# One encoder layer on eight cores: the residual stream with channels on partitions, layer norm sums by token ranges, attention weights in three blocks, and the halo kept

### What is the reference?

```python
def _trunk_layer(x, c, k_cache, v_cache, conv_cache, ...):
    mod = silu(c) @ w_ada + b_ada
    sh1, sc1, gt1, sh2, sc2, gt2 = split(mod, 6)
    h = _rmsnorm(x, norm1_g) * (1 + sc1) + sh1
    q, k, v, glu_in, gates = split(h @ w_in)        # 1024, 256, 256, 2048, 2048 columns
    g_a, g_b = split(sigmoid(gates), 2)
    att = sliding_window(q, k, v)   # chunks of 64 queries, own chunk and 128 keys before it, a sink per head
    z = a * sigmoid(g)                                       # glu_in = [a | g]
    y = depthwise_conv(z, width=31) + dw_b
    y = _layernorm(y, ln_g, ln_b); y = y * sigmoid(y)
    x = x + gt1 * ((g_a * (att @ w_attn_out) + g_b * (y @ w_conv_out)) @ w_out)
    h2 = _rmsnorm(x, norm2_g) * (1 + sc2) + sh2
    gate, up = split(h2 @ w_ffn_up, 2)
    x = x + gt2 * ((silu(gate) * up) @ w_ffn_down)           # D_FF = 2816
    return x     # the result is _rmsnorm(x, final_g), beside new k, v and conv caches
```

### What was edited?

x and y now have channels on partitions, three blocks of 384 tokens per pass, and are laid out so by the host. A norm sums squares over channels by seven additions and a matmul with ones for each quarter of the block; the row of reciprocal roots is stored to DRAM and read back to all partitions. Gains, gates and biases then are per-partition scalars. Output and down projection take the weights as the stationary side. Layer norm sums take four ranges of 288 tokens on 32 partitions each, over all eight channel chunks, and their moments take the same way over DRAM. Attention weights lie in three blocks of 128 per head pair, and their copy from PSUM is three instructions. Keys, values and 32 GLU columns of the halo are kept from pass 0 for pass 1. New keys, GLU rows and caches are stored and loaded with channels on partitions.

```diff
+        self.xt = din("xt", [6, 128, 8 * 384])
+        self.xh = din("xh", [128, 8 * 128])
...
+        self.x0 = [cut(51264 + 12288 * i, [8, 384], F32) for i in range(3)] + [cut(88128, [8, 128], F32)]
+        self.sqx = [cut(92224 + 12288 * i, [8, 384], F32) for i in range(2)]
+        self.x1 = [cut(92264 + 12288 * i, [8, 384], F32) for i in range(2)]
...
-        self.pnb = [cut(41008 + 2048 * i, [4, 256], BF16) for i in range(3)]
-        self.PTs = [cut(47152 + 2048 * i, [2, 4, 128], BF16) for i in range(2)]
+        self.pnb = [cut(41008 + 1536 * i, [4, 192], BF16) for i in range(3)]
+        self.pnh = [cut(41008 + 1536 * i, [2, 384], BF16) for i in range(3)]
+        self.PTs = [cut(47152 + 2048 * i, [4, 2, 128], BF16) for i in range(2)]
         self.smst = cut(51248, [3, 12], F32)
...
-            order = x(1, 2, 3) + n(1, 2, 3) + x(0)
-            order += q(0, 0) + n(0) + x(4) + q(1, 0) + x(5) + n(4) + k(0) + x(6) + n(5) + v(0, 1) + x(7) + n(6) + v(2, 3) + n(7)
-            order += q(0, 1) + x(8) + q(1, 1) + x(9) + n(8) + k(1) + n(9) + [("constants", 0, 0)] + v(4, 5, 6, 7)
-            order += q(0, 2) + q(1, 2) + [("taps", 0, 0)] + k(2) + [("taps", 1, 0)] + v(8, 9)
+            order = one("x", 0) + one("x", HALO) + one("mod", 0) + one("mod", 1) + one("u", 0) + one("u", HALO) + one("m", 0) + one("m", HALO)
+            order += one("x", 1) + one("mod", 2) + one("u", 1) + one("m", 1) + one("mod", 3) + one("mods") + one("h", 0)
+            order += q(0, 0) + one("h", 1) + one("x", 2) + q(0, 1) + one("u", 2) + one("h", HALO) + q(1, 0) + one("m", 2) + one("h", 2)
+            order += q(1, 1) + k(0) + one("constants") + v(0, 1, 2, 3) + q(0, 2) + q(1, 2)
+            order += one("taps", 0) + k(1) + v(4, 5, 6) + one("taps", 1) + k(2) + v(7, 8, 9)
         else:
-            order = [i for h in range(2) for bi in range(3) for i in q(h, bi)] + [i for bi in range(3) for i in k(bi)]
-            order += v(0, 1, 2, 3) + [("taps", 0, 0)] + v(4, 5, 6) + [("taps", 1, 0)] + v(7, 8, 9)
-        return order + [("kn", t, 0) for t in self.new_key_tiles(s)]
+            order = q(0, 0) + one("u", 2) + q(0, 1) + one("y", 0) + q(0, 2) + one("y", 1) + [i for bi in range(3) for i in q(1, bi)]
+            order += [i for bi in range(3) for i in k(bi)] + v(1, 2, 3) + one("taps", 0) + v(4, 5, 6) + one("taps", 1) + v(7, 8, 9)
...
+    def down_turns(self):
+
+        return [(ch, bi, 4 * ch + k) for ch in range(2) for bi in range(3) for k in range(4)]
...
+    def down_units(self, s):
+
+
+        at = {}
+        add = lambda turn, *what: at.setdefault(turn, []).append(what)
+        for bi, first in enumerate((0, 4, 13) if s == 0 else ()):
+            u = ("n1", 1, bi)
+            for c in range(8):
+                add(first + c // 2, "square", u, c)
+            add(first + 5, "unit", u)
+            for c in range(8):
+                add(first + 7 + c // 2, "norm", u, c)
+        for bi in range(2):
+            add(16 + 4 * bi, "unit", ("nf", s, bi))
+            for c in range(8):
+                add(17 + 4 * bi + c // 4, "final", ("nf", s, bi), c)
+        return at
+
...
+        at = {9: [("unit", ("n2", s, 0))], 17: [("unit", ("n2", s, 1))], 24: [("unit", ("n2", s, 2))]}
+        for bi in range(3):
+            for c in range(8):
+                turn = 12 + 8 * bi + c // 2 if bi < 2 else 26 + c // 4
+                at.setdefault(turn, []).append(("norm", ("n2", s, bi), c))
+        return at
...
+    def pe_unit(self, u, bank):
         nc, pe = self.nc, self.pe
-        done = self.sig("pe_norm1")
-        pe.wait_ge(self.sig("d_identb"), 0)
-        pe.wait_ge(self.sig("dve_norm1"), ("xn", s, t))
-        ps = self.claim(self.ring(5, 3), ("xt", s, t), self.sig(other(t) + "_norm1")).bitcast(BF16)
-        xn = self.normalised(s, t)
-        for c in range(8):
-            m = nc.tensor.transpose(out=ps[:, c * 128:(c + 1) * 128], in_=xn[:, c * 128:(c + 1) * 128], identity=self.identb[:, :])
-        m.then_inc(done.sem, done.count(("xt", s, t)))
+        done = self.sig("pe_unit")
+        pe.wait_ge(self.sig("dve_pro"), "onesf")
+        pe.wait_ge(self.sig("dve_sum" if u[:2] == ("n1", 0) else "pool_sum"), ("sum", u, 7))
+        ps = self.claim(bank, u, self.sig("act_unit"))
+        w = self.width(u) // 4
+        for r in range(4):
+            m = nc.tensor.matmul(ps[32 * r:32 * r + 32, 0:w], lhsT=self.onesf[:, :], rhs=self.sums(u)[:, w * r:w * r + w], start=True, stop=True,
+                                 tile_position=(0, 32 * r))
+        m.then_inc(done.sem, done.count(u))
...
-            pn = self.pnb[n % 3]
-            for half in range(2):
-                for k in range(4):
-                    c0 = 128 * (4 * half + k)
-                    m = nc.tensor.transpose(out=ps[:, c0:c0 + 128], in_=pn[:, k, 128 * half:128 * half + 128], identity=self.identb[:, :])
+            pn = self.pnh[n % 3]
+            for place, (third, h) in enumerate(((0, 0), (0, 1), (2, 0), (2, 1), (1, 0), (1, 1))):
+                m = nc.tensor.transpose(out=ps[:, 128 * place:128 * place + 128], in_=pn[:, h, 128 * third:128 * third + 128],
+                                        identity=self.identb[:, :])
...
+        if half == 0:
+            self.claim(6, ("lsum", s), self.sig("act_ln"))
+            self.claim(7, ("lsqs", s), self.sig("dve_ln"))
+        sums, squares = self.banks[6], self.banks[7]
+        for c in range(4 * half, 4 * half + 4):
+            pe.wait_ge(self.sig("act_conv"), ("u", s, c))
+            for by in ("act_sq", "dve_sq", "pool_sq"):
+                pe.wait_ge(self.sig(by), (s, c))
+            for ps, x in ((sums, self.uT[:, c, :]), (squares, self.ysq[c % 4])):
+                for r in range(4):
+                    m = nc.tensor.matmul(ps[32 * r:32 * r + 32, 0:LN_W], lhsT=self.onesb[:, :], rhs=x[:, LN_W * r:LN_W * r + LN_W], start=(c == 0),
+                                         stop=(c == 7), tile_position=(0, 32 * r))
+        m.then_inc(done.sem, done.count((s, half)))
...
+        for turn, (bi, c) in enumerate(self.out_turns()):
+            name = f"wo{c // 4}"
+            v = self.weight(s, name)
+            key = ("wo", s, turn)
+            pe.wait_ge(self.sig("pool_gate"), (s, 7, bi))
             ps = self.claim(self.ring(0, 6), key, self.sig("dve_out"))
+            n0, n1 = NB[bi]
+            c0 = (c % 4) * 128
             for kc in range(8):
-                m = nc.tensor.matmul(ps[:, :], lhsT=self.M[:, kc, 128 * t:128 * t + 128], rhs=v[:, kc, :], start=(kc == 0), stop=(kc == 7))
+                m = nc.tensor.matmul(ps[:, 0:384], lhsT=v[:, kc, c0:c0 + 128], rhs=self.M[:, kc, n0:n1], start=(kc == 0), stop=(kc == 7))
             m.then_inc(done.sem, done.count(key))
...
+        for turn, kh, ch, bi, c in self.down_order():
+            key = ("dn", s, turn)
             name = f"dn{2 * ch + kh}"
             v = self.weight(s, name, 11)
             pe.wait_ge(self.sig("dve_up"), ("up", s, 65 if kh == 1 else 32))
             if kh == 0:
-                bank[t] = self.claim(self.ring(0, 5), key, self.sig("dve_down"))
+                bank[turn] = self.claim(self.ring(0, 6), key, self.sig("dve_down"))
+            n0, n1 = NB[bi]
+            c0 = (c % 4) * 128
             for kc in range(11):
-                m = nc.tensor.matmul(bank[t][:, :], lhsT=self.actT[:, 11 * kh + kc, 128 * t:128 * t + 128], rhs=v[:, kc, :],
+                m = nc.tensor.matmul(bank[turn][:, 0:384], lhsT=v[:, kc, c0:c0 + 128], rhs=self.actT[:, 11 * kh + kc, n0:n1],
                                      start=(kh == 0 and kc == 0), stop=(kh == 1 and kc == 10))
...
+        i = nc.scalar.activation(out=self.cst[k][:, 0:w], in_=self.bank(u)[:, 0:w], func=AF.Sqrt, scale=1.0 / D, bias=self.epsT[:, 0:1])
...
+        x = self.cst[self.ring_of(u)][:, 0:self.width(u) // 4]
+        i = self.nc.vector.reciprocal(out=x, in_=x)
+        i.then_inc(done.sem, done.count(u))
...
+        i = self.nc.vector.tensor_tensor(out=self.hT[:, c, n0:n0 + 384], in0=self.source(u, c), in1=self.rrow[k], op=ALU.mult)
...
+            pts, ps = self.PTs[n % 2], self.bank(("pt", s, n)).bitcast(BF16)
+            sides = ps[:, 512:768].rearrange("p (h q) -> p h q", h=2)
+            nc.vector.tensor_copy(out=pts[:, 0:4:3, :, :], in_=ps[:, 0:512].rearrange("p (z h q) -> p z h q", z=2, h=2))
+            nc.vector.tensor_copy(out=pts[0:64, 2, :, :], in_=sides[0:64])
+            self.dve_copy(pts[64:128, 1, :, :], sides[64:128], done, ("pt", s, n))
...
+        for o0, o1, b in self.batches(u):
+            x = self.source(u, c)[:, o0:o1]
+            i = self.nc.vector.scalar_tensor_tensor(out=x, in0=bank[:, o0:o1], scalar=self.modT[:, gate, c, b:b + 1], in1=x, op0=ALU.mult,
+                                                    op1=ALU.add)
...
+        m = nc.gpsimd.tensor_tensor(out=x, in0=x, in1=self.sqr[n % 3], op=ALU.add)
+        m.then_inc(done.sem, done.count(("sum", u, c)))
...
```

(90 more changed lines are left out.)

1236 lines of the change are left out of this document (550 added, 686 removed).

### What did one profiled run look like?

The page is one execution under the profiler, slowest core; times in us unless marked ns, Lnnn a source line. Parts: engine busy times, 40 slices in busy tenths (PEclk is TensorE's granted clock), DMA queues, the critical chain, the costliest instruction groups (busy, mean ns, idle before and its releaser), DMA issues.

```text
span 1344.0 us, 27585 instructions; the slowest of 8 cores (1338.8 to 1344.0 us)
## 1 busy us (share of the span) xinstructions
PE 1278.4 (95%) x9704; PEld 721.5 (54%) x9704; DVE 594.1 (44%) x1621; ACT 536.2 (40%) x1441; POOL 318.6 (24%) x435
## 2 busy tenths in 40 slices
PE   1699999999999999999999999999999999999997
PEld 1365555555654565565445655555655456666443
DVE  0355666477227322223373466655822732222125
ACT  1445677455116411113362377654621641111013
POOL 1103444310336100001221154441033610000121
PEclk9999999999999999999999999999999999999999
DMA  9917554488651533854528354557333263444223
GB/s 168 221 33 154 113 107 96 96 207 156 126 94 33 95 67 71 166 133 103 137 110 156 81 122 97 106 105 208 75 64 64 35 123 67 75 79 86 45 59 126
DMA packets 36548, 143.07 MB, mean 106 GB/s; under 512 B 7417, under 2 KB 9465, under 8 KB 26805
## 3 DMA queue, kind: packets, MB, share of 16 engines
q0 software_dynamic: 12576, 83.65, 35.3%
q1 hardware_dynamic: 23837, 57.67, 14.9%
HBM read 193.56 MB, written 11.40 MB: 152 GB/s over the span
## 4 chain that ended last, share of the span: by engine, by line
PE 83%; DMA 6%; DVE 3%; ACT 3%; issue 3%; POOL 2%; DVEq 0%; ACTq 0%; POOLq 0%
PE psum_all L809 24%; PE psum_all L756 17%; PE psum_all L827 11%; PE psum_all L648 9%; DMA wsl<-wg 6%; PE psum_all L509 5%; PE psum_all L667 5%; PE psum_all L594 3%; PE psum_all L778 2%; PE psum_all L610 2%; DVE hT L1258 2%; PE psum_all L579 1%; PE psum_all L516 1%; ACT arena L867 1%; POOL arena L1809 1%
## 5 line engine op out<-in xcount | busy, mean ns | idle before, releaser
L809 PE MATMUL psum_all<-hT,wsl 128*128 128x384 bf16 x2112 | 345.4, 326 | 2.8 <-ACT hT L877 1.2
L809 PEld LDWEIGHTS psum_all<-hT,wsl 128*128 128x128 bf16 x2112 | 205.8, 98 | 140.5 <-issue 5.7
L1600 DVE TENSOR_TENSOR arena<-psum_all,arena 128x384 bf16<-128x384 f32 x132 | 73.3, 557 | 256.8 <-PE psum_all L809 245.7
L827 PE MATMUL psum_all<-wsl,arena 128*128 128x512 bf16 x792 | 172.9, 379 | 0.0
L1113 ACT ACTIVATE arena<-psum_all 128x384 bf16<-128x384 f32 x132 | 64.6, 494 | 259.3 <-PE psum_all L809 256.0
L958 ACT ACTIVATE arena<-arena 128x193 f32<-128x193 f32 x288 | 128.0, 446 | 71.7 <-DVE arena L1370 71.6
L1756 POOL TENSOR_TENSOR arena<-arena 128x384 bf16<-128x384 f32 (+2 forms) x152 | 123.1, 831 | 140.1 <-DVE arena L1377 140.0
L318 POOL DMA_DIRECT2D wsl<-wg x68 | 38.2, 562 | 487.3 <-PE psum_all L809 238.6
L756 PE MATMUL psum_all<-hT,wsl 128*128 128x384 bf16 x768 | 141.0, 327 | 4.1 <-ACT arena L1046 2.2
L648 PE MATMUL psum_all<-hT,wsl 128*128 128x416 bf16 (+2 forms) x768 | 142.7, 331 | 0.0
L756 PE MATMUL psum_all<-arena,wsl 128*128 128x384 bf16 x768 | 141.8, 327 | 0.0
(11 more groups left out here) (133 smaller groups left out, 1320.1 us busy)
## 6 DMA issues: line engine op xcount, KB each, us to landing
wsl<-wg POOLq DMA_DIRECT2D x67, 1024.0 KB, 10.1
arena<-xp SPq DMA_DIRECT2D x34, 512.0 KB, 11.0
wsl<-wd POOLq DMA_DIRECT2D x8, 1408.0 KB, 11.0
yp<-arena SPq DMA_DIRECT2D x16, 512.0 KB, 2.7
arena<-arena SPq DMA_DIRECT2D x64, 78.2 KB, 2.4
arena<-arena SPq DMA_DIRECT2D x64, 78.2 KB, 2.3
arena<-arena SPq DMA_DIRECT2D x64, 78.1 KB, 2.3
arena<-arena SPq DMA_DIRECT2D x64, 78.1 KB, 3.6
```

The source lines that it names most:

```text
L809: m = nc.tensor.matmul(ps[:, 0:384], lhsT=v[:, kc, c0:c0 + 128], rhs=self.hT[:, kc, n0:n1], start=(kc == 0), stop=(kc == 7))
L827: m = nc.tensor.matmul(bank[t][:, :], lhsT=self.actT[:, 11 * kh + kc, 128 * t:128 * t + 128], rhs=v[:, kc, :], start=(kh == 0 and kc == 0) ...
L1600: i = nc.vector.tensor_tensor(out=self.actT[:, 2 * gi + fc, n0:n1], in0=self.bank(key)[:, 0:384], in1=self.sgs[turn % 2], op=ALU.mult)
```

### How fast was the old version?

| | |
|---|---|
| time, median of 2 runs | 1346.38 us (1346.34 to 1346.41) |
| the profiled execution | 1345.73 us, span 1344.0 us |
| spans of the eight cores | 1338.8 to 1344.0 us |
| TensorE matmul busy (PE) | 1278.4 us, 95% |
| VectorE, ScalarE, GpSimd busy | 594.1, 536.2, 318.6 us |
| L467, five-column modulation matmuls | x256, 7.8 us busy; 26.3 us idle before them, for weights |
| L648, GLU matmuls | x768, 142.7 us; 416 columns on average |
| L656, transposes of the last GLU rows | 4.6 us |
| L545 and L543, transposes of the caches | 1.4 and 1.1 us |
| PE busy in 0:20, 20:30, 30:40, 40:60 us | 2.98, 1.00, 2.59, 14.18 us |
| small transfers within the arena (78 KB) | 2.3 us from issue to landing |
| weight loads (1024 KB) | 10.1 us from issue to landing |

### What was expected?

The prediction took TensorE to bound the kernel nearly everywhere. From 1346 us it took off 51 for TensorE work and added 7 for the tail and 3 for new waits, giving 1305 us, range 1286 to 1327.

### Did it help?

The kernel now needs 8.4% more time.

The kernel after takes 1457.92 us (median of 11 runs) against 1346.34 us, a ratio of 1.0844 with a 95% interval of 1.0795 to 1.0893: about 112 us slower. In some executions the cores of one die show a lower granted clock and the time is longer; three of the eleven were such, and the ratios here leave them out. The profiled run ends at 1457.69 us with a span of 1456.1 us on its slowest core, so the two traces differ by 112.1 us in their spans.

A forecast was written before the change was run, and what follows sets the result against it.

The forecast's parts named there:

- TensorE bounds the kernel, and its work shrinks by 51 us: Whole kernel: TensorE busy 1278.4 of 1344.0 us; 57 us of work taken out, 6 us of f32 matmuls added, net 51 less.
- A microsecond of TensorE work is a microsecond of time: Whole kernel: each microsecond of TensorE work removed saves about a microsecond of time, so 51 us less work counts in full.
- The prologue stays bound by weights: Start of the kernel: the landing of the first weights still sets its length, so no time was added there.
- the strongest way to the slower side: Row round trips queue behind weight loads: 15 us at start, 30 in stages, 8 in tail, 1358 us; slower given 0.05.
- Norm 2's round trip fits into eight up-turns, 3 us of new waits: Norm 2: its last block is wanted only eight up-turns, some 21 us, later; 3 us allowed for new waits.
- GpSimd's sums take three quarters of 1347 ns and fit: Norm sums on GpSimd: adding 384 f32 takes three quarters of 1347 ns; seven per 10.5 us block fit.
- The tail grows by 7 us: End of the kernel: the last block's norm chain before its store lengthens the tail from 8.4 to 15 us, so 7 more.

### Why was the prediction wrong?

It forecast 1305 us (range 1286 to 1327) and a gain; the kernel takes 1457.92 us, 8.4% more than the 1346.34 us before.

**The main cause** is that each norm now passes its row of reciprocal roots through DRAM, in the middle of queues that take their instructions in order. TensorE's idle time rose from 65.6 to 194.0 us. With the rows put on all partitions by one f32 matmul in place of the two transfers, the kernel took 1396.34 us: 62 of the 112 us come back, 27 of them at the start, the rest mostly in the up and down projections and the projections of pass 1, behind the norms. **The second cause** is that GpSimd adds up the squares of norm 2: with these summed by matmuls as well, the kernel took 1376.58 us, 20 us less again. The other 30 us lie mostly at the start (14 us later than before) and in the gated and down projections (14 and 7 us). Why the gated ones take longer is open: starting the layer norm steps later changed one pause of 7.4 us for a wait of 8.4 us for weights, which in the first gated stage share the transfer engines with three reloads of x and the moments of the layer norm.

Point by point:

- *TensorE bounds the kernel, and its work shrinks by 51 us.* Right in direction, smaller in size. Busy time fell by 16.3 us, and 26 us of clock loss work against it (below), so the work itself fell by 42 us. Attention's transposes, a quarter fewer, gave 8.1 us (44.6 to 36.5) and not 11.2, and the ones-matmuls, 76 and not 68, cost 8.3 and not 6. Also, the spans of neighbouring matmuls overlap in the profile: the busy times of PE's groups before add up to 1357 us where the engine was busy for 1278.4. Taking out a group gives back less than its row shows.
- *A microsecond of TensorE work is a microsecond of time.* This step failed, and with it the sum. It fits the kernel before: with eight pauses of TensorE put into it, 68.5 us of standing and 19 us of lower clock made 90.6 us of time. It is no guide to the kernel after, where work on other engines was put ahead of TensorE. A norm block there is finished by gain on VectorE, square on ScalarE, seven additions on GpSimd, a matmul, a root, a reciprocal, two transfers and scalings on three engines, for 384 tokens at once in place of 128. TensorE meets the ones-matmul in its own order; it stood there 40.7 us for GpSimd's additions and 37.6 us, at the start, for VectorE's, and what it would have multiplied meanwhile stood behind it.
- *The prologue stays bound by weights.* This step failed by the largest single amount: the first projection starts at 86.9 us and not at 44.8. The chain of the start holds 36.7 us of row transfers while weights are landing (7.2, 13.0, 3.2, 4.9 and 8.4 us) and a halo of x that lands after 29.2 us. Without the row transfers it starts at 60.2 us; a block of x that lands 21 us after its issue then stands in the chain, and an order that puts less behind that block started at 53.3 us but gained nothing in the whole. The prediction had named rows queued behind weights as the strongest way to the slower side, but gave it 15 us at the start, 30 in the stages, and little chance.
- *Norm 2's round trip fits into eight up-turns, 3 us of new waits.* This step failed. In output and up projections TensorE's idle time grew by 28 us, nearly all of it in four waits for the sums of the second and third block (6.7, 8.2, 7.0 and 5.7 us). The slack was counted for the first use of the last block's result; the waits stood earlier, at the matmul that takes the sum. And they were not made by the round trip alone: with the rows by matmul they were still 6.4, 4.4, 6.4 and 5.2 us, with GpSimd's sums gone too 1.9, 1.3, 2.1 and 1.1. Nor was there slack to use: with the rows by matmul and these matmuls met three turns later, the kernel became slower, 1421.52 against 1396.34 us, with 12.9 us of waiting in the up projection.
- *GpSimd's sums take three quarters of 1347 ns and fit.* The size was right, 967 ns measured. The conclusion missed: seven such additions per 10.5 us block fit as throughput, and for the first block TensorE waits only 0.4 us. For the next ones they come late, since gains and squares then share VectorE and ScalarE with the scalings of the block before, and GpSimd has two multiplications of its own among the additions; with these given to VectorE the kernel gained 12 us.
- *The tail grows by 7 us.* It grew by 3.9, from 9.3 to 13.2 us after the last matmul; the round trip in it took 1.54 + 3.01 us.
- *The clock* had no term. TensorE's pauses go with a granted clock at the 1.2 GHz level: 13 stretches, 82 us in all ahead of the tail, in which the engine was busy for 58.9 us, so 29.4 us lost (before: 3.4). That pauses bring it is shown by the kernel before with the eight pauses of 8.5 us in its up projections: each had such a stretch, in which 19 us were lost in all. In the kernel after it makes 26 of the 112 us.

The account of the slowest core: idle time +128.4, work -42.3, clock +26.0, together +112.1 us.

### What carries over to other kernels?

That an engine is 95% busy tells what a removed instruction is worth only as long as the engine does not have to wait for what replaces it. For each new step that the busy engine will meet in its queue, work out when its operand is ready, through every in-order queue on the way, and not only whether each engine has room.

Before a statistic goes over DRAM to all partitions, price a matmul with ones in its place. Here the round trip of a row, 192 KB on the way back, cost 4.6 us at best and 20 us under weight loads, where the wider matmul cost TensorE about 0.6 us more and the wider reciprocal VectorE 1.8 us more; the kernel gained 62 us.

A pause of the matmul engine of several us should be priced with its clock, here 8.5 + 2.4 us.

### What did the runs show of the hardware that was not expected?

- A store of 1.5 KB took 1.54 us with little else moving and 7.24 us while weights were loading; one of 0.5 KB took 13.01 us there.
- Eight pauses of TensorE, 68.5 us together, made the kernel 90.6 us longer; the lower clock that goes with them accounts for 19 us of the rest.
- A VectorE reciprocal of 96 f32 columns took 0.76 us and one of 384 took 2.56 us (7.9 and 6.7 ns per column); the latter is 4.6 times a multiplication of two f32 tiles of 384 columns (0.56 us).
- GpSimd's addition of 384 f32 columns took 1.00 us on its own and 1.29 us in the two cases where VectorE multiplied f32 tiles all the while (at 474.9 and 1149.6 us in the kernel after).
